# ScalarE's piece of attention or recurrence ahead of its weight rounding, in every slot of the middle part

## The edit

In ACT's loop over the middle slots, `side(n)` is called first, ahead of `split_early(n + 3)`, and no longer behind `forget_gates`, `evacuate` and `ada_evac`. All else stays.

```diff
         for n in range(N0, N1):
+            side(n)
             split_early(n + 3)
             if n == N0 + 1:
                 forget_gates(0)
...
             if n == ADA1_AT:
                 ada_evac(34)
-            side(n)
             if n in (101, 102):
```

## What the kernel has to compute

```python
h = rms_norm(x, norm_w[layer]) * (1 + scale) + shift
proj = h @ w_in
q_a, k_a, v_a, z_a, q_b, f_b, i_b, z_b = split_cols(proj, ...)
o_a = swa_sinks(rms_norm(q_a), rms_norm(k_a), v_a, k_past, v_past, sinks)
f = lb + (1.0 - lb) * sigmoid(f_b)
o_b = hgrn2_recurrence(q_b, (1.0 - lb) * sigmoid(-f_b), i_b, log(f), s0)
mix = concatenate([o_a * silu(z_a), rms_norm(o_b) * silu(z_b)])
x = x + gate * (mix @ w_out)
```

## Where the time went without the edit

| what | value |
|---|---|
| median of 3 runs | 1394.72 us (1390.54 to 1398.65) |
| profiled execution, its device time | 1392.68 us |
| its span | 1391.1 us |
| PE busy | 1344.0 us, 97% |
| DVE busy | 745.1 us, 54% |
| ACT busy | 588.3 us, 42% |
| mean granted clock of PE | 0.983 |

### One profiled run, no edit

One profiled execution on the slowest core, in us unless ns is written; L12 is line 12 of the kernel. 1 busy time (PEld: TensorE's weight loads), 2 busy tenths in 40 slices (PEclk: granted clock), 3 DMA queues, 4 the chain that ended last, 5 costly groups with the idle time before them and its releaser, 6 DMA issues.

```text
span 1391.1 us, 26519 instructions
## 1 busy us (share of the span) xinstructions
PE 1344.0 (97%) x10410; PEld 1238.5 (89%) x10410; DVE 745.1 (54%) x1496; ACT 588.3 (42%) x915; POOL 82.6 (6%) x161
## 2 busy tenths in 40 slices
PE   6899988999999999999999899999999999999997
PEld 3588887888898989888999799999999999999996
DVE  2435466655477777766444664535445344454441
ACT  4443245455555565656332543333333333333331
POOL 4000002000001110110000000000000000000011
PEclk9899999999999999999999999999999999999999
DMA  8999985654466767667789364646556454544551
GB/s 269 318 301 316 330 305 178 206 152 144 151 212 196 251 204 237 202 216 267 248 273 346 92 189 145 212 137 211 164 168 211 136 151 137 154 148 152 164 166 33
DMA packets 264165, 281.56 MB, mean 202 GB/s; under 512 B 9690, under 2 KB 260035, under 8 KB 263443
## 3 DMA queue, kind: packets, MB, share of 16 engines
q1 hardware_dynamic: 258332, 258.81, 58.9%
q0 software_dynamic: 5744, 21.51, 4.7%
HBM read 269.66 MB, written 12.47 MB: 203 GB/s over the span
## 4 chain that ended last, share of the span: by engine, by line
PE 91%; DVE 3%; DMA 2%; ACT 2%; issue 1%; SPq 0%; POOL 0%; ACTq 0%; POOLq 0%; DVEq 0%
PE pproj L637 16%; PE pproj L638 15%; PE pproj L639 15%; PE pproj L655 7%; PE pproj L657 7%; PE pproj L656 7%; PE bank L665 4%; PE pproj L699 2%; PE pproj L701 2%; PE pproj L700 2%; PE bank L677 2%; DMA adaw<-in_ada_w 1%; PE bank L710 1%; PE bank L899 1%; PE bank L737 1%
## 5 line engine op out<-in xcount | busy, mean ns | idle before, releaser
L637 PE MATMUL pproj<-hh,wh 128*128 128x320 f32 x1216 | 378.9, 312 | 4.5 <-DVE hl L1643 4.5
L639 PE MATMUL pproj<-hh,wl 128*128 128x320 f32 x1216 | 376.9, 310 | 0.0
L638 PE MATMUL pproj<-hl,wh 128*128 128x320 f32 x1216 | 376.8, 310 | 0.0
L1545 DVE TENSOR_TENSOR wl<-raw,wh 128x1024 fp32r<-128x1024 f32 x180 | 219.7, 1225 | 276.4 <-ACT wh L1122 274.1
L1122 ACT ACTIVATE wh<-raw 128x1024 fp32r<-128x1024 f32 x180 | 190.3, 1058 | 344.2 <-PE pproj L639 338.2
L637 PEld LDWEIGHTS pproj<-hh,wh 128*128 128x128 f32 x1216 | 229.2, 188 | 10.0 <-issue 8.1
L638 PEld LDWEIGHTS pproj<-hl,wh 128*128 128x128 f32 x1216 | 229.4, 189 | 0.0
L639 PEld LDWEIGHTS pproj<-hh,wl 128*128 128x128 f32 x1216 | 229.3, 189 | 0.0
L655 PE MATMUL pproj<-hh,wh 128*128 128x320 f32 x640 | 207.9, 325 | 0.0
L657 PE MATMUL pproj<-hh,wl 128*128 128x320 f32 x640 | 199.4, 312 | 0.0
L656 PE MATMUL pproj<-hl,wh 128*128 128x320 f32 x640 | 199.4, 312 | 0.0
(11 more groups left out here) (326 smaller groups left out, 1664.2 us busy)
## 6 DMA issues: line engine op xcount, KB each, us to landing
adaw<-in_ada_w SPq DMA_DIRECT2D x184, 512.0 KB, 7.3
raw<-in_odd_w_in SPq DMA_DIRECT2D x128, 512.0 KB, 3.7
raw<-in_even_w_in SPq DMA_DIRECT2D x104, 512.0 KB, 5.3
raw<-in_even_w_out SPq DMA_DIRECT2D x32, 512.0 KB, 6.2
raw<-in_odd_w_out SPq DMA_DIRECT2D x32, 512.0 KB, 3.3
s<-in_state_hgrn POOLq DMA_DIRECT2D x8, 512.0 KB, 6.2
out_sh_s<-s POOLq DMA_DIRECT2D x8, 512.0 KB, 4.3
adaw_gap<-in_ada_w SPq DMA_DIRECT2D x8, 512.0 KB, 8.8
```

Source lines behind the costliest of these rows:

```text
L637: mm(out, wh[:, q, k, cs], oph[:, kk, :], start=(kk == 0), stop=False)
L638: mm(out, wh[:, q, k, cs], opl[:, kk, :], start=False, stop=False)
L639: last = mm(out, wl[:, q, k, cs], oph[:, kk, :], start=False, stop=(kk == KC - 1))
L1545: tt(wl[:, q], raw[:, q], wh[:, q].bitcast(F32), ALU.subtract).then_inc(lo_ready, 1)
```

## Measured

The kernel needs nearly the same time, 0.44% more.

The changed kernel took 1398.93 us (median of 7 runs, 1397.67 to 1402.96) against 1393.08 us for the kernel before (7 runs). The ratio is 1.0044, with a 95% interval of 1.0027 to 1.0060: 6.1 us slower by the ratio (the two medians differ by 5.9 us). 1.0 lies outside the interval, though the ratio is under the 0.5% that the prediction took as the least that can be told. The profiled execution has a span of 1396.1 us, 5.0 us over the old one.

A forecast was written before the change was run, and what follows sets the result against it. It took TensorE, busy for 97% of a 1391.1 us span, as the bound. Terms of 2.5 (scores), 1.0 (clock) and 0.7 (slots 56 to 59) made 4.2 us more, 1398.9 from the 1394.72 median; predicted 1398, range 1391.5 to 1403.5.

The forecast's parts named there:

- A: Likeliest case: a new wait of PE in slot 36 for the sample-query copies, giving 1398 us; chance 0.66.
- Slots 32 and 33: Head means 0.6 us late in slot 32; PE's 1.81 us wait gone in slot 33, next head norm at 233.95 against 233.89.
- Slot 34: Squares at 237.5 against 237.45; PE is there at 236.8 and waits 1.5 us.
- Slot 35 and the first scores: Rounding runs 244.5 to 245.5, sample-query copies end at 253.2 instead of 250.2, PE's first scores start 2.5 us later.
- The clock behind the wait: PE's low clock behind the wait of 4 us before the first scores: 1.0 us lost, bounds 0 and 1.6.
- The second entry: Clock of 0.93 over 46.72 us, costing 3.3 us before the change: may vanish or double, taken as 0, bounds -3.3 and +3.3.
- Slots 56 to 59: Gates now behind the rounding, so PE's recurrence scores start 0.7 us later, bounds 0 and 2.
- Attention and recurrence slots, weights: Attention slots 37 to 58, recurrence slots 60 to 111 and weight loads: cost 0 each; recurrence bound above 1 us.
- A page of the Trainium skill beside this: Slot 33's gates: about 2.66 us per table switch with drain would make the sum 6 us; no drain counted.
- B: Rival: only the gain shows, PE losing its 1.81 us wait and 1.6 us of clock: 1391.3 us; chance 0.10.
- C: Rival: being first starts nothing earlier in most slots, effects of slots 33 to 36 cancel: 1394.7 us, give or take 1; chance 0.15.
- D: Rival: the DVE and ACT loop of the attention slots becomes the bound, 7 us on top of 4.2: 1406 us; chance 0.09.

The follow-up runs named there:

- e3: Against the kernel before: side piece first in every middle slot but 35, where the rounding stays first; 1.0007 of the kernel before.
- e6: Against the kernel before: side piece first in every middle slot but 56, 57 and 58; 1.0041 of the kernel before, 5.7 us slower.
- e8: Against the kernel before: side piece first in every middle slot but 35, 56, 57 and 58; 0.9996 of the kernel before.
- e7: Against the kernel before: side piece first in slot 35 alone; 1.0045 of the kernel before, 6.3 us slower.
- e1: Against the kernel before: side piece first in slots 32 to 35 alone; 1.0042 of the kernel before, 5.9 us slower.
- e9: Against the changed kernel: POOL's masked copy for head 0 also waits until VectorE has written qeb; 1.0041 of the kernel before.
- e5: Against the kernel before: in every middle slot rounding first, then side piece, then gates and evacuations; 1389.8 us, 0.9979 of the kernel before.
- e2: Against the kernel before: side piece first from slot 36 on, old order in slots 32 to 35; 1.0001 of the kernel before.
- e4: Against the kernel before: in slot 33 alone, side piece put between rounding and gates; 0.9975 of the kernel before, 3.5 us faster.

## Looking back

### Why the prediction was right, by its own steps

1398 us was predicted and 1398.93 measured, by the mechanism that was held likeliest (A): the wait for the sample queries stands where it was foretold, at 4.0 us. That the time itself agrees within 1 us is in part luck. The cost was 6.1 us and not 4.2, and the kernel before has a median of 1393.08 over 7 runs and not the 1394.72 on which the sum was put; the two errors of nearly 2 us cancel. Slot by slot, with the old trace's times for the prediction:

- *Slots 32 and 33.* PE's wait at L797 and the low clock behind it are gone. The head norm was to start 0.06 us later than before; in the profile it starts at 234.62, 0.73 us later, of which 0.64 is the later start of the squares in slot 32 (226.17 against 225.53), which comes from ahead of the changed slots.
- *Slot 34.* A wait of 1.5 us was predicted and 1.1 found, 1.65 in e3, e6 and e8.
- *Slot 35 and the first scores.* The rounding was to start at 244.5 and starts at 245.03, the copies at 250.2 and do at 250.74: both with the same shift of about 0.6 from slot 32. The scores came 3.1 us later where 2.5 was forecast. The step holds, and e3 and e7 show it from both sides.
- *The clock behind the wait.* This term was mis-sized: 1.0 was taken, with an upper bound of 1.6, and the stretch behind the wait lost 2.6. The other traces with a wait here of 3.4 or 4.0 us lost 2.7 (e6) and 1.7 (e1, e7, e9). So the bound was too low, but the length of the wait does not set the loss: e1, with the same 4.0 us as the changed kernel, lost 0.9 us less. In the 8 us behind the start of the scores its clock is 0.79, and that of the changed kernel 0.68:

```profile
253.82:261.82 8.00, 8.00 (x97) 7.71 (x98) 6.75 (x16) 2.39 (x6) 0.00 (x0) 0.79 0.64 200
```

- *The second entry*, the stretches near 279 and 297 us, was taken as 0 in bounds of 3.3; it gave back 1.5. That the change brought this is not shown. Between 264 and 320 us the eleven traces lose 1.7 us (changed kernel, e1, e5, e7), 3.4 us (kernel before, e2, e4, e9) or 5.0 us (e3, e6, e8) to the lower level, with next to no wait of PE there, and there is one trace of each kernel. The prediction laid it to how small matmuls fall in time; no run tests that.
- *Slots 56 to 59.* 0.7 was forecast and 1.6 found. The rounding's chain was right: the lower half started at 400.02, which is 396.1 on the scale of the old trace (less the 3.94 us of the mark of slot 44), against 396.0. What was missing is 0.8 us of scan beside POOL's copy (e9). The bound of 2 held it.
- *Attention and recurrence slots, weights.* Cost 0 was right: e2 changed 76 slots, and apart from L899 its list of waits holds 0.2 us.
- *A page of the Trainium skill beside this.* The Trainium skill (ScalarE: Activation LUTs, What ACT_TABLE_LOAD costs) has a drain behind each table load. By that rule the squares of slot 34 would have come some 2 us later. The trace after shows 233.46 for the load, 234.75 for the sigmoid, and the squares at 238.17 behind DVE, so again no drain.

The sum of 4.2 us stands against 5.0 us of span and 6.1 us by the ratio. In the profiled execution the terms came out as 3.1 for the scores (0.6 of it from ahead of slot 32), 2.6 for the clock, -1.5 for the second entry and 1.6 at L899: 5.8 us, against 5.6 at the mark of slot 60 and 5.0 at the end of the middle part. Rivals B and C are refuted by the wait at L815, D by e2 and by the long stretches of the changed kernel, in which PE is busy throughout. The extra 1 us between span and medians lies within the interval.

Open: what else the other executions lose. The profiled executions of e1 and e7 have spans of 1394.2 and 1394.0 us, 3 us over that of the kernel before, while their medians are about 6 us over. A trace shows one execution, and its stretches of low clock are its own. Both of these traces are of the kind that loses only 1.7 us between 264 and 320 us and 1.7 behind the wait; others lost up to 3.3 us more in the one place and 1.0 in the other. That could make up the difference, but no other execution of e1 or e7 was seen.

### What to carry to other kernels

Before a piece is moved ahead in a queue, list what the passed step feeds on other engines' in-order queues: here a rounding with three slots of reserve for PE had none for DVE, which stood behind it with the piece that PE wanted next. Put the step that another queue waits for into the gap in which this engine waits anyway, and move the piece only past work that nobody waits for soon (gates, evacuations): that order gained 2.9 us where the blunt move lost 6. Count a term of the clock with a wide range: the same wait of 4.0 us cost 1.7 us of clock in one trace and 2.7 in another. One slot of 80 made nearly the whole result, so look for the slot whose cover is thinnest, not at the mean.

### What the runs showed of the hardware

**The low clock is not a function of the wait alone.** The same wait of 1.81 us at L797 was followed by a clock of 0.75 in the kernel before and by full clock in e7. The wait ended at 234.55 us in e2 and at 235.42 in e7. From 235 to 240 us, e2 first, then e7:

```profile
235.00:240.00 5.00, 5.00 (x26) 5.00 (x25) 4.90 (x9) 1.66 (x3) 0.00 (x0) 0.66 0.00 0
```
```profile
235.00:240.00 5.00, 4.58 (x31) 4.42 (x32) 4.86 (x9) 2.54 (x4) 0.00 (x0) 1.00 0.01 5
```

The orders up to slot 34 are the same in both, and in e7 the clock stayed full up to the next wait. Around waits of 3.4 and 4.0 us at L815 the clock fell to the lower level each time: in the changed kernel and e6 already within the wait (0.79 and 0.82 over its 4.0 us), in e1, e7 and e9 only behind it. Behind waits of 0.8 us at L815 (e3, e8) and of 1.7 us at L771 (e1, e3, e6, e8, e9) it did not fall. The stretches between 264 and 320 us show that it also falls where PE has not waited at all.

**A scan of VectorE takes longer beside a POOL copy.** Two scans of 128 x 320 took 1.54 us alone and 2.34 beside POOL's masked copy of 1.27 us, in the changed kernel, e2 and e3; with the copy moved away (e9) they took 1.54. One scan bears all of it: the longest of the changed kernel is 1.60 us, where the kernel before has 0.83 at most. The Trainium skill has a rule for it: SBUF — State Buffer, Who interferes with whom, says that a VectorE instruction with two inputs in SBUF contends with a GpSimd instruction that reads SBUF, and that the ports they share are an exclusive lock. The runs agree, with 0.8 us here.
